# Attention value products split into two groups of 64 tokens, score products issued alternately from the two row halves of the array

## The chip, the cores and the metric

One program on one core of a Trainium2 chip. The metric is the device time of the program in microseconds (us), the median of the timed runs; the profile shows one execution. Engines: PE is TensorE's matmul stream, PEld its weight loads, DVE is VectorE, ACT is ScalarE, POOL is GpSimd.

## What is computed

An encoder trunk of two layers on 256 tokens of width 1024, in float32. Each layer has a SwiGLU half-step before and after a mixer. The mixer of layer 0 pools over time, that of layer 1 is attention in a band with sinks; beside either, 4 heads attend to a memory of 256 rows. Cut to what the change touches:

```python
CHUNK, HEAD_DIM, WINDOW_CHUNKS = 64, 64, 2
# layer 1, per chunk of 64 queries: keys of this chunk and of the one before it (128)
logits = einsum('bcqkgd,bcskd->bckgqs', qc, kb) * d ** -0.5
logits = where(valid, logits, -1e30)          # the first chunk has no chunk before it
p = softmax(concatenate([logits, sink], -1), -1)[..., :-1]
out = einsum('bckgqs,bcskd->bcqkgd', p, vb)   # 12 heads, 4 key/value heads
# both layers, 4 heads over the 256 memory rows
logits = einsum('bshd,bmhd->bhsm', q, k) * HEAD_DIM ** -0.5
out = einsum('bhsm,bmhd->bshd', softmax(logits, -1), v)
h = h + concatenate([y_mix, y_mem], -1) @ w_out
```

## The kernel before

The 256 tokens are two tiles `t` of 128. Dense products (lines 1568 to 1571, 1615 to 1617, 1702 to 1706) split each float32 operand into a high and a low part and multiply three times: `w_hi` is made by ACT (L662), `w_lo` by DVE (L1027), both from weights that stream in. Every engine has its own program in a fixed order, written by hand; engines wait for each other through counting semaphores (`score_done`, `max_ready`, `probs_ready`, `pT_ready`, `o_done`, `o_ready` and others). PE's program is one long row of dense products; the attention is cut into eight rounds whose steps are hung between the dense products by hooks (`first_scores`, `first_values`, `part_00` and so on).

```python
ROUNDS = [("mem", 0, 0, MEMH, 2 * P), ("mem", 1, 0, MEMH, 2 * P),
          ("band", 0, 0, 8, P), ("band", 1, 0, 8, P), ("band", 0, 8, 4, P), ("mem", 0, 0, MEMH, 2 * P),
          ("band", 1, 8, 4, P), ("mem", 1, 0, MEMH, 2 * P)]
```

An entry is kind, token tile t, first head, number of heads, number of keys. Rounds 0 and 1 belong to layer 0 (near 230 to 255 us), rounds 2 to 7 to layer 1 (near 680 to 735 us). The steps of a round r:

- PE `scores(r)`: a head's dimension is 64, so an operand occupies partitions 0 to 63 (w = 0, even heads) or 64 to 127 (w = 1, odd heads); w also picks one of two PSUM banks. `slots(r)` lists all heads of w = 0 first, then those of w = 1. Memory rounds use L1802, band rounds of tile 0 L1806, band rounds of tile 1 three products per head (L1809 and L1810 for its first 64 tokens, L1811 for its last 64).
- DVE `maxima(r)` (L1324 to L1334): the mask and the row maxima. ACT `exponentials(r)` (L883, L885).
- PE `turn_probs(r)` (L1821): transposes. DVE `probs_copy(r)` (L1346): two copies into `pT`, one for each w; each releases half of the next step.
- PE `values(r)`: memory rounds L1834 (two products per head, added up in PSUM), band rounds of tile 0 L1840, each with all 128 tokens as columns of the array. Band rounds of tile 1 (rounds 3 and 6) already have two products per head, for tokens 0 to 63 (L1842) and 64 to 127 (L1843), since these see different keys; they write PSUM partitions 0 to 63 and 64 to 127.
- DVE `output(r)` (L1357) divides; PE `turn_y` (L1526) transposes the result for the output product, ACT `split` (L703) and DVE `split` (L1065) make its high and low part.

What stands behind the rounds in the programs matters too: on PE in layer 0 `pool_products` (L1865) behind `values(0)` waits for ACT's copies of the pooled sums (L952), and the output product (L1615) behind `values(1)` waits for DVE's `split` of Y0 (L1065). On ACT the cast of a weight unit (L662) follows `exponentials(2)`. On DVE `maxima(3)`, the low part of that unit (L1027), `kv_copy` (L1226) and `head_sums` come before `probs_copy(2)`; and behind `maxima(6)` stand one low part (L1027) and then `output(5)`, for which PE's `turn_y(1, 0, 1)` waits.

Of the kernel before, what the change touches and what calls it, by code (L numbers as in the profile page):

```python
# [14 lines left out]
P = 128  # L15
D = 1024
S = 256
# [5 lines left out]
HD = 64  # L23
MIXER = 768
NHA = MIXER // HD
KVH = 4
GQA = NHA // KVH
# [5 lines left out]
CHUNK = 64  # L33
# [105 lines left out]
LAYER_ROUNDS = [(0, 2), (2, 8)]  # L139
# [34 lines left out]
def encoder_kernel(nc, a, out):  # L174

    with ExitStack() as ctx:
        def sb(name, shape, dt=F32):
            return ctx.enter_context(nc.sbuf_tensor(name, shape, dt))

        def sem(name):  # L180
            return ctx.enter_context(nc.semaphore(name))
# [42 lines left out]
        v_mixed = sb("v_mixed", [P, KVH * HD])  # L224
# [86 lines left out]
        score_done = sem("score_done")  # L311
# [4 lines left out]
        o_done = sem("o_done")  # L316
# [96 lines left out]
        def slots(r):  # L413

            kind, t, h0, nh, width = ROUNDS[r]
            return [(w * (nh // 2) + q, w, q, 2 * q + w) for w in range(2) for q in range(nh // 2)]

        def score_view(r):

            kind, t, h0, nh, width = ROUNDS[r]  # L420
            bank = ROUND_BANK[r]
            return ps[:, bank:bank + 2, 0:nh // 2 * width].rearrange("p w (q k) -> p w q k", k=width)

        def scale_view(r):
# [16 lines left out]
        def by_half(x):  # L441

            return x.rearrange("p (q w) -> p w q", w=2)
# [568 lines left out]
        def _(dve):  # L1012
            step_count = [0]

            def link(ins):

                step_count[0] += 1
                ins.then_inc(dve_step, 1)
                dve.wait_ge(dve_step, step_count[0])
# [295 lines left out]
            def maxima(r):  # L1315

                kind, t, h0, nh, width = ROUNDS[r]
                mx, neg = row_max[:, r % 2, 0:nh], neg_max[:, r % 2, 0:nh]
                scale_of = by_half(scale_view(r))
                dve.wait_ge(score_done, r + 1)  # L1320
                if r >= 2:
                    dve.wait_ge(probs_ready, 2 * (r - 1))
                if (kind, t) == ("band", 0):
                    link(nc.vector.memset(score_view(r)[0:CHUNK, :, :, CHUNK:P], NEG_INF))  # L1324
                link(nc.vector.tensor_reduce(slot_order(mx), score_view(r), AX.X, ALU.max))
                dve.wait_ge(head_scaled, scaled_by(r))
                if kind == "band":
                    s = by_half(sinks[:, h0:h0 + nh])
                    link(nc.vector.tensor_tensor(slot_order(mx), slot_order(mx), scale_of, ALU.mult))
                    link(nc.vector.tensor_tensor(slot_order(mx), slot_order(mx), s, ALU.max))  # L1330
                    nc.vector.tensor_tensor(slot_order(sink_p[:, r % 2, 0:nh]), s, slot_order(mx), ALU.subtract)
                    nc.vector.tensor_scalar(neg, mx, -1.0, None, ALU.mult).then_inc(max_ready, 1)
                else:
                    nc.vector.scalar_tensor_tensor(out=slot_order(neg), in0=slot_order(mx), scalar=-1.0, in1=scale_of,  # L1334
                                                   op0=ALU.mult, op1=ALU.mult).then_inc(max_ready, 1)

            def probs_copy(r):

                kind, t, h0, nh, width = ROUNDS[r]
                dn = den[:, r % 2, 0:nh]  # L1340
                if r >= 2:
                    dve.wait_ge(o_done, r - 1)
                part = nh * width // 2
                for b in range(2):
                    dve.wait_ge(probs_turned, 2 * r + b + 1)
                    nc.vector.tensor_copy(pT[:, r % 2, b * part:(b + 1) * part],  # L1346
                                          ps[:, ROUND_BANK[r] + b, 0:part]).then_inc(pT_ready, 1)
                dve.wait_ge(probs_ready, 2 * r + 2)
                if kind == "band":
                    link(nc.vector.tensor_tensor(dn, dn, sink_p[:, r % 2, 0:nh], ALU.add))  # L1350
                link(nc.vector.reciprocal(dn, dn))

            def output(r):
                kind, t, h0, nh, width = ROUNDS[r]
# [166 lines left out]
        def _(pe):  # L1521
# [270 lines left out]
            def scores(r):  # L1792
                kind, t, h0, nh, width = ROUNDS[r]
                dst = score_view(r)
                if r >= 2:
                    pe.wait_ge(o_ready, r - 1)
                    pe.wait_ge(probs_ready, 2 * (r - 1))
                for _, w, q, head in slots(r):
                    rows = slice(w * HD, (w + 1) * HD)
                    if kind == "mem":  # L1800
                        qs = mqT[rows, q, :] if r < LAYER_ROUNDS[0][1] else qT[rows, NHA // 2 + q, :]
                        mm = pe.matmul(dst[:, w, q, :], qs[:, t * P:(t + 1) * P], mkT[rows, q, :], start=True, stop=True)  # L1802
                        continue
                    qs, ks = qT[rows, (h0 + head) // 2, :], kT[rows, (h0 + head) // GQA, :]
                    if t == 0:
                        mm = pe.matmul(dst[:, w, q, :], qs[:, 0:P], ks[:, 0:P], start=True, stop=True)  # L1806
                    else:

                        pe.matmul(dst[0:CHUNK, w, q, 0:CHUNK], qs[:, P:P + CHUNK], ks[:, P:P + CHUNK], start=True, stop=True)  # L1809
                        pe.matmul(dst[0:CHUNK, w, q, CHUNK:P], qs[:, P:P + CHUNK], ks[:, CHUNK:P], start=True, stop=True)  # L1810
                        mm = pe.matmul(dst[CHUNK:P, w, q, :], qs[:, P + CHUNK:S], ks[:, P:S], start=True, stop=True)  # L1811
                mm.then_inc(score_done, 1)

            def turn_probs(r):
                kind, t, h0, nh, width = ROUNDS[r]
# [8 lines left out]
            def values(r):  # L1824
                kind, t, h0, nh, width = ROUNDS[r]
                for n, w, q, head in slots(r):
                    if q == 0:
                        pe.wait_ge(pT_ready, 2 * r + w + 1)
                    dst = ps[:, ROUND_BANK[r], head * HD:(head + 1) * HD]
                    if kind == "mem":  # L1830
                        v = mkv_sb[:, :, 256 + head * HD:256 + (head + 1) * HD]
                        for b in range(2):
                            j = (2 * n + b) * P
                            mm = pe.matmul(dst, pT[:, r % 2, j:j + P], v[:, b, :], start=(b == 0), stop=(b == 1))  # L1834
                        continue
                    g = (h0 + head) // GQA * HD
                    v = kv_sb[:, t, 256 + g:256 + g + HD]
                    turned_probs = pT[:, r % 2, n * P:(n + 1) * P]
                    if t == 0:
                        mm = pe.matmul(dst, turned_probs, v, start=True, stop=True)  # L1840
                    else:
                        pe.matmul(dst[0:CHUNK, :], turned_probs[:, 0:CHUNK], v_mixed[:, g:g + HD], start=True, stop=True)  # L1842
                        mm = pe.matmul(dst[CHUNK:P, :], turned_probs[:, CHUNK:P], v, start=True, stop=True)  # L1843
                mm.then_inc(o_done, 1)

            def turn_y(l, t, b):
                turn(f"Y{l}", ycat, t, b)
# [252 lines left out]
```

## Time and profile before

| | |
|---|---|
| timed runs | 935.15, 934.63, 934.32 us; median 934.63 us |
| profiled execution | 935.0 us, its span 933.2 us |
| PE busy | 925.1 us, 99% of the span |
| PE loading weights | 786.1 us, 84% |
| DVE, ACT, POOL busy | 68%, 54%, 5% |
| granted TensorE clock | 1.00 of full speed over the span |
| HBM | 178 GB/s over the span |

A row of the timeline begins with the start and the length in us; `xN` counts instructions merged into it; brackets name the idle time of that engine before it and what ended it. A float32 product of the attention appears as two instructions, called passes below: the eight products of round 2's values are x16. Matmuls are pipelined, so the length of one (0.2 to 0.5 us) is not the distance to the next.

### The profile page before, as it was taken

What the parts mean: (1) busy time and instruction counts of PE and PEld (TensorE: products, weight loads), DVE (VectorE), ACT (ScalarE), POOL (GpSimd) and SP (SyncE); (2) the same over time, 40 slices, a digit from 0 to 9 for tenths busy, and PEclk for the clock granted to TensorE, in tenths of its full rate; (3) what the DMA queues carried; (4) which work ended last, traced back from release to release, by engine and by line L of the source; (5) the groups of instructions that cost most, each with busy time, mean ns of one, the idle gap of its engine ahead of it and who ended that gap; (6) DMA issues with size and microseconds to landing.
All of it is one profiled execution on the core that took longest, in us unless ns stands there. A gap on an engine that the chain in (4) does not pass through costs nothing.

```text
span 933.2 us, 15026 instructions
## 1 busy us (share of the span) xinstructions
PE 925.1 (99%) x5041; PEld 786.1 (84%) x5041; DVE 630.3 (68%) x963; ACT 499.4 (54%) x746; POOL 50.5 (5%) x82
## 2 busy tenths in 40 slices
PE   8999999999999999999999999999999999999998
PEld 6788888888888888888888888888888888888887
DVE  5866566686567857566778866666877776675664
ACT  5744454464645545454464545446676555454542
POOL 2020120003000000000000000000221000000000
PEclk9999999999999999999999999999999999999999
DMA  8877556546136755656446765655433267555551
GB/s 272 273 220 230 192 178 203 181 146 215 46 99 216 220 187 184 198 168 216 136 153 208 219 196 170 221 183 181 144 127 114 72 218 228 182 183 191 170 176 45
DMA packets 136866, 167.02 MB, mean 179 GB/s; under 512 B 10776, under 2 KB 101632, under 8 KB 136832
## 3 DMA queue, kind: packets, MB, share of 16 engines
q1 hardware_dynamic: 135472, 164.67, 54.8%
q0 software_dynamic: 1184, 1.83, 0.8%
q8 instruction: 20, 0.33, 0.1%
q14 instruction: 14, 0.11, 0.0%
q10 hardware_dynamic: 176, 0.07, 0.0%
HBM read 165.48 MB, written 1.05 MB: 178 GB/s over the span
## 4 chain that ended last, share of the span: by engine, by line
PE 97%; DVE 1%; DMA 1%; SPq 0%; ACT 0%; issue 0%; ACTq 0%
PE ps L1568 30%; PE ps L1569 18%; PE ps L1706 8%; PE ps L1704 8%; PE ps L1702 8%; PE ps L1615 5%; PE ps L1617 5%; PE ps L1616 5%; PE ps L1571 4%; PE ps L1526 2%; PE ps L1834 1%; PE ps L1821 1%; DMA w_raw<-in_ffn_w_gate_up_dram 1%; PE ps L1865 1%; PE ps L1802 0%; PE ps L1854 0%
## 5 line engine op out<-in xcount | busy, mean ns | idle before, releaser
L1568 PE MATMUL ps<-mainT,w_hi 128*128 128x512 f32 (+1 forms) x1260 | 439.7, 393 | 2.4 <-DVE w_lo L1027 2.1
L1569 PE MATMUL ps<-mainT,w_lo 128*128 128x256 f32 (+1 forms) x1436 | 385.1, 278 | 0.0
L1027 DVE TENSOR_TENSOR w_lo<-w_raw,w_hi 128x1024 fp32r<-128x1024 f32 x296 | 350.1, 1220 | 45.0 <-ACT w_hi L662 44.4
L662 ACT CAST w_hi<-w_raw 128x1024 fp32r<-128x1024 f32 x296 | 298.9, 1047 | 25.4 <-PE ps L1571 11.5
L1568 PEld LDWEIGHTS ps<-mainT,w_hi 128*128 128x128 f32 x1260 | 236.3, 188 | 54.5 <-DVE w_lo L1027 3.2
L1569 PEld LDWEIGHTS ps<-mainT,w_lo 128*128 128x128 f32 x1436 | 271.1, 189 | 7.2
L715 ACT COPY gate_up_f<-ps 128x512 f32<-128x512 f32 x88 | 51.1, 581 | 113.1 <-PE ps L1571 107.6
L1111 DVE TENSOR_TENSOR gate_up_f<-ps,gate_up_f 128x256 f32<-128x256 f32 x88 | 37.3, 424 | 106.0 <-ACT gate_up_f L715 106.0
L1706 PE MATMUL ps<-w_hi,actT_lo 128*128 128x512 f32 x320 | 98.9, 390 | 0.0
L1704 PE MATMUL ps<-w_lo,actT_hi 128*128 128x512 f32 x320 | 98.9, 390 | 0.0
L1702 PE MATMUL ps<-w_hi,actT_hi 128*128 128x512 f32 x320 | 98.6, 389 | 0.0
L721 ACT ACTIVATE gate_up_f<-gate_up_f 128x256 f32<-128x256 f32 x88 | 36.8, 418 | 104.6 <-DVE gate_up_f L1118 104.6
L1128 DVE TENSOR_TENSOR actT_lo<-gate_up_f,actT_hi 128x512 fp32r<-128x512 f32 x40 | 27.7, 692 | 66.9 <-ACT actT_hi L733 66.9
L1706 PEld LDWEIGHTS ps<-w_hi,actT_lo 128*128 128x128 f32 x320 | 60.1, 188 | 12.9
L1704 PEld LDWEIGHTS ps<-w_lo,actT_hi 128*128 128x128 f32 x320 | 60.1, 188 | 12.6
L1702 PEld LDWEIGHTS ps<-w_hi,actT_hi 128*128 128x128 f32 x320 | 60.0, 188 | 11.4
L733 ACT CAST actT_hi<-gate_up_f 128x512 fp32r<-128x512 f32 x40 | 24.9, 622 | 78.4 <-PE ps L1706 73.9
L1571 PE MATMUL ps<-mainT,w_hi 128*128 128x512 f32 x176 | 65.7, 396 | 0.0
L1122 DVE SCALAR_TENSOR_TENSOR gate_up_f<-gate_up_f 128x256 f32<-128x256 f32 x88 | 37.1, 421 | 22.7 <-ACT gate_up_f L721 22.7
L1118 DVE TENSOR_TENSOR gate_up_f<-gate_up_f,pT 128x256 f32<-128x256 f32 x88 | 36.5, 415 | 0.3 <-issue 0.2
L1571 PEld LDWEIGHTS ps<-mainT,w_hi 128*128 128x128 f32 x176 | 33.2, 188 | 4.1
L1113 DVE TENSOR_TENSOR gate_up_f<-ps,gate_up_f 128x256 f32<-128x256 f32 x88 | 36.4, 414 | 0.0
(205 smaller groups left out, 820.6 us busy)
## 6 DMA issues: line engine op xcount, KB each, us to landing
w_raw<-in_ffn_w_gate_up_dram SPq DMA_DIRECT2D x352, 256.0 KB, 3.8
w_raw<-in_ffn_w_down_dram SPq DMA_DIRECT2D x176, 256.0 KB, 3.4
w_raw<-in_w_in_dram SPq DMA_DIRECT2D x32, 256.0 KB, 3.3
w_raw<-in_w_out_dram SPq DMA_DIRECT2D x32, 256.0 KB, 3.3
w_raw<-in_w_mem_kv_dram SPq DMA_DIRECT2D x16, 256.0 KB, 3.2
w_raw<-in_w_kv_dram SPq DMA_DIRECT2D x8, 256.0 KB, 3.7
ycat<-in_mem_dram SPq DMA_DIRECT2D x1, 1024.0 KB, 7.8
out_dram<-h SPq DMA_DIRECT2D x4, 256.0 KB, 2.0
```

Of the source, the lines that this page charges most:

```text
L662: ins = nc.scalar.copy(half(w_hi[s], b), half(w_raw[s], b))
L715: nc.scalar.copy(gate_up_f[:, :, fb, :], ps[:, GU_BANK + 2 * fb:GU_BANK + 2 * fb + 2, S:2 * S]).then_inc(parts_copied, 1)
L1027: ins = nc.vector.tensor_tensor(half(w_lo[s], b), half(w_raw[s], b), half(w_hi[s], b).bitcast(F32), ALU.subtract)
L1568: pe.matmul(dst[:, :, tokens], wh, both[:, k, :, tokens], start=start, stop=False)
L1569: mm = pe.matmul(dst[:, 0, tokens], wl, both[:, k, 0, tokens], start=False, stop=False)
L1571: mm = pe.matmul(dst[:, :, tokens], wh, both[:, k, :, tokens], start=False, stop=True)
L1615: pe.matmul(dst, x_hi, wh, start=start, stop=False)
L1616: pe.matmul(dst, x_hi, wl, start=False, stop=False)
L1617: return pe.matmul(dst, x_lo, wh, start=False, stop=stop)
L1702: pe.matmul(dst[n], xh, wh[n], start=first and fc == 0, stop=False)
L1704: pe.matmul(dst[n], xh, wl[n], start=False, stop=False)
L1706: mm = pe.matmul(dst[n], xl, wh[n], start=False, stop=False)
```

## The change

Values: every round now multiplies tokens 0 to 63 and tokens 64 to 127 separately, as rounds 3 and 6 did; each half writes its own 64 PSUM partitions. Scores: for each pair of heads the product of w = 0 and that of w = 1 stand next to each other; in tile 1 the order within a pair is first tokens with own chunk, last tokens, first tokens with the chunk before. `score_done` and `o_done` now count twice a round, once for each of the two last products, and their waits on DVE follow.

```diff
                 scale_of = by_half(scale_view(r))
-                dve.wait_ge(score_done, r + 1)
+                dve.wait_ge(score_done, 2 * (r + 1))
...
-                dve.wait_ge(o_done, r + 1)
+                dve.wait_ge(o_done, 2 * (r + 1))
...
-                for _, w, q, head in slots(r):
-                    rows = slice(w * HD, (w + 1) * HD)
+                for q in range(nh // 2):
+
                     if kind == "mem":
-                        qs = mqT[rows, q, :] if r < LAYER_ROUNDS[0][1] else qT[rows, NHA // 2 + q, :]
-                        mm = pe.matmul(dst[:, w, q, :], qs[:, t * P:(t + 1) * P], mkT[rows, q, :], start=True, stop=True)
+                        for w in range(2):
+                            rows = slice(w * HD, (w + 1) * HD)
+                            qs = mqT[rows, q, :] if r < LAYER_ROUNDS[0][1] else qT[rows, NHA // 2 + q, :]
+                            mm = pe.matmul(dst[:, w, q, :], qs[:, t * P:(t + 1) * P], mkT[rows, q, :], start=True, stop=True)
+                            if q == nh // 2 - 1:
+                                mm.then_inc(score_done, 1)
                         continue
...
+                    for to, qs, ks in pair:
+                        pe.matmul(to[0:CHUNK, 0:CHUNK], qs[:, P:P + CHUNK], ks[:, P:P + CHUNK], start=True, stop=True)
+                    for to, qs, ks in pair:
+                        pe.matmul(to[CHUNK:P, :], qs[:, P + CHUNK:S], ks[:, P:S], start=True, stop=True)
+                    for to, qs, ks in pair:
+                        mm = pe.matmul(to[0:CHUNK, CHUNK:P], qs[:, P:P + CHUNK], ks[:, CHUNK:P], start=True, stop=True)
...
                         for b in range(2):
                             j = (2 * n + b) * P
-                            mm = pe.matmul(dst, pT[:, r % 2, j:j + P], v[:, b, :], start=(b == 0), stop=(b == 1))
+                            for i in range(2):
+                                tokens = slice(i * CHUNK, (i + 1) * CHUNK)
+                                mm = pe.matmul(dst[tokens, :], pT[:, r % 2, j + i * CHUNK:j + (i + 1) * CHUNK], v[:, b, :],
+                                               start=(b == 0), stop=(b == 1))
...
-                    if t == 0:
-                        mm = pe.matmul(dst, turned_probs, v, start=True, stop=True)
-                    else:
-                        pe.matmul(dst[0:CHUNK, :], turned_probs[:, 0:CHUNK], v_mixed[:, g:g + HD], start=True, stop=True)
-                        mm = pe.matmul(dst[CHUNK:P, :], turned_probs[:, CHUNK:P], v, start=True, stop=True)
+                    early = pe.matmul(dst[0:CHUNK, :], turned_probs[:, 0:CHUNK], v if t == 0 else v_mixed[:, g:g + HD],
+                                      start=True, stop=True)
+                    late = pe.matmul(dst[CHUNK:P, :], turned_probs[:, CHUNK:P], v, start=True, stop=True)
```

Only PE's row changes; DVE's and ACT's stand as before. On PE, where the scores of round 3 begin (behind a dense product of the memory's keys and values), a row before was, for each head, the first tokens' two products and the last tokens' one:

```order
L1617 MATMUL ps<-w_hi,sideT_lo 128x512
L1809 MATMUL ps<-kT,shared 64x64
L1810 MATMUL ps<-kT,shared 64x64
L1811 MATMUL ps<-kT,shared 64x128
L1809 MATMUL ps<-kT,shared 64x64
```

At the same place now (L1820 is the old L1809, L1822 the old L1811, L1824 the old L1810; x2 are the even and the odd head):

```order
L1617 MATMUL ps<-w_hi,sideT_lo 128x512
L1820 MATMUL ps<-kT,shared 64x64 x2
L1822 MATMUL ps<-kT,shared 64x128 x2
L1824 MATMUL ps<-kT,shared 64x64 x2
L1820 MATMUL ps<-kT,shared 64x64 x2
```

The number of products is the same; heads of the two row halves now alternate. On PE, the values of round 2, between dense products of the last projection, before:

```order
L1616 MATMUL ps<-w_lo,mainT 128x512
L1617 MATMUL ps<-w_hi,mainT 128x512
L1840 MATMUL ps<-kv_sb,pT 128x64 x8
L1615 MATMUL ps<-w_hi,mainT 128x512
L1616 MATMUL ps<-w_lo,mainT 128x512
```

and now, where the pair repeats eight times:

```order
L1616 MATMUL ps<-w_lo,mainT 128x512
L1617 MATMUL ps<-w_hi,mainT 128x512
L1859 MATMUL ps<-kv_sb,pT 64x64
L1861 MATMUL ps<-kv_sb,pT 64x64
L1859 MATMUL ps<-kv_sb,pT 64x64
```

Eight products of 128 tokens became sixteen of 64, at the same place. On PE, the values of memory round 1, between the transposes of the pooled result and the output product:

```order
 L1526 MATMUL ps<-ident,ycat 128x128 x12
-L1834 MATMUL ps<-mkv_sb,pT 128x64 x8
+L1851 MATMUL ps<-mkv_sb,pT 64x64 x16
 L1615 MATMUL ps<-w_hi,yT_hi 128x512
 L1616 MATMUL ps<-w_lo,yT_hi 128x512
```

Here too the count doubles and the neighbours stay.

## Rows read from the trace of the kernel before

**Rows 1.** Part 1 of the page: busy us (share of the span) and instructions of each engine.
```profile
PE 925.1 (99%) x5041; PEld 786.1 (84%) x5041; DVE 630.3 (68%) x963; ACT 499.4 (54%) x746; POOL 50.5 (5%) x82
```

**Rows 2.** Stretches: length, busy of PE, PEld, DVE, ACT, POOL; clock, DMA share, GB/s.
```profile
20.00:30.00 10.00, 7.83 (x41) 6.00 (x41) 7.73 (x14) 7.19 (x12) 0.00 (x0) 1.00 0.92 313
...
680.00:740.00 60.00, 59.99 (x442) 48.81 (x441) 45.01 (x93) 37.23 (x97) 7.08 (x7) 1.00 0.33 106
```

**Rows 3.** Timeline of PE: values of rounds 2, 3 and 5, with dense products beside them.
```profile
695.24 0.40 PE L1617 MATMUL ps<-w_hi,mainT 128*128 128x512 f32 x1
695.48 1.89 PE L1840 MATMUL ps<-kv_sb,pT 128*128 128x64 f32 x16
...
697.49 0.39 PE L1616 MATMUL ps<-w_lo,mainT 128*128 128x512 f32 x1
...
702.23 0.40 PE L1617 MATMUL ps<-w_hi,mainT 128*128 128x512 f32 x1
702.56 0.27 PE L1842 MATMUL ps<-v_mixed,pT 128*64 128x64 f32 x1
...
703.98 0.39 PE L1616 MATMUL ps<-w_lo,mainT 128*128 128x512 f32 x1
...
720.24 1.89 PE L1834 MATMUL ps<-mkv_sb,pT 128*128 128x64 f32 x16
```

**Rows 4.** Timeline of PE: scores of rounds 2 and 4.
```profile
681.12 1.71 PE L1806 MATMUL ps<-kT,shared 64*128 64x128 f32 x16
...
707.48 0.72 PE L1806 MATMUL ps<-kT,shared 64*128 64x128 f32 x8
```

**Rows 5.** A stretch of L1802 alone, scores of round 5: PE busy (instructions), clock, DMA.
```profile
709.00:709.10 0.10, 0.07 (x2) 1.00 0.64 225
```

**Rows 6.** Timeline of PE: scores of rounds 3 and 6, their first and last passes.
```profile
685.70 0.27 PE L1809 MATMUL ps<-kT,shared 64*64 64x64 f32 x1
...
685.81 0.22 PE L1809 MATMUL ps<-kT,shared 64*64 64x64 f32 x1
685.87 0.22 PE L1810 MATMUL ps<-kT,shared 64*64 64x64 f32 x1
...
687.38 0.22 PE L1810 MATMUL ps<-kT,shared 64*64 64x64 f32 x1
...
718.50 0.27 PE L1809 MATMUL ps<-kT,shared 64*64 64x64 f32 x1
...
719.25 0.22 PE L1810 MATMUL ps<-kT,shared 64*64 64x64 f32 x1
```

**Rows 7.** Timelines of ACT, PE and DVE in layer 0, behind rounds 0 and 1.
```profile
244.03 0.42 ACT L952 COPY kT<-ps 96x256 f32<-96x256 f32 x1
...
244.90 2.82 PE L1865 MATMUL ps<-shared,kv_sb 96*128 96x192 f32 x16
...
253.06 1.29 DVE L1065 TENSOR_TENSOR yT_lo<-ps,yT_hi 128x512 fp32r<-128x512 f32 x2
...
254.20 0.48 PE L1615 MATMUL ps<-w_hi,yT_hi 128*128 128x512 f32 x1
```

**Rows 8.** Timelines of DVE, ACT and PE in layer 1.
```profile
683.00 0.48 DVE L1324 MEMSET ps<- 64x512 f32 x1 [1.73 <-PE ps L1806]
...
685.47 0.21 ACT L883 ACTIVATE sink_p<-sink_p 128x8 f32<-128x8 f32 x1 [4.13 <-DVE neg_max L1332]
...
690.17 2.36 DVE L1027 TENSOR_TENSOR w_lo<-w_raw,w_hi 128x1024 fp32r<-128x1024 f32 x2 [0.57 <-ACT w_hi L662]
...
694.56 1.28 DVE L1346 COPY pT<-ps 128x512 f32<-128x512 f32 x2
...
720.87 1.22 DVE L1027 TENSOR_TENSOR w_lo<-w_raw,w_hi 128x1024 fp32r<-128x1024 f32 x1
...
722.17 0.42 DVE L1357 TENSOR_TENSOR ycat<-ps,den 128x256 f32<-128x256 f32 x1
...
722.72 0.60 PE L1526 MATMUL ps<-ident,ycat 128*128 128x128 f32 x4
```

More of the change, by code:

```diff
@@ L1341, in probs_copy @@
                 if r >= 2:
-                    dve.wait_ge(o_done, r - 1)
+                    dve.wait_ge(o_done, 2 * (r - 1))
                 part = nh * width // 2
@@ L1797, in scores @@
                     pe.wait_ge(probs_ready, 2 * (r - 1))
-                for _, w, q, head in slots(r):
-                    rows = slice(w * HD, (w + 1) * HD)
+                for q in range(nh // 2):
                     if kind == "mem":
-                        qs = mqT[rows, q, :] if r < LAYER_ROUNDS[0][1] else qT[rows, NHA // 2 + q, :]
-                        mm = pe.matmul(dst[:, w, q, :], qs[:, t * P:(t + 1) * P], mkT[rows, q, :], start=True, stop=True)
-                        continue
-                    qs, ks = qT[rows, (h0 + head) // 2, :], kT[rows, (h0 + head) // GQA, :]
-                    if t == 0:
-                        mm = pe.matmul(dst[:, w, q, :], qs[:, 0:P], ks[:, 0:P], start=True, stop=True)
-                    else:
-                        pe.matmul(dst[0:CHUNK, w, q, 0:CHUNK], qs[:, P:P + CHUNK], ks[:, P:P + CHUNK], start=True, stop=True)
-                        pe.matmul(dst[0:CHUNK, w, q, CHUNK:P], qs[:, P:P + CHUNK], ks[:, CHUNK:P], start=True, stop=True)
-                        mm = pe.matmul(dst[CHUNK:P, w, q, :], qs[:, P + CHUNK:S], ks[:, P:S], start=True, stop=True)
@@ L1812, in scores @@
-                mm.then_inc(score_done, 1)
+                        for w in range(2):
[4 more added lines that the diff above has]
+                                mm.then_inc(score_done, 1)
+                        continue
@@ new lines, in scores @@
+                    pair = []
+                    for w in range(2):
+                        rows = slice(w * HD, (w + 1) * HD)
+                        head = h0 + 2 * q + w
+                        pair.append((dst[:, w, q, :], qT[rows, head // 2, :], kT[rows, head // GQA, :]))
+                    if t == 0:
+                        for to, qs, ks in pair:
+                            mm = pe.matmul(to, qs[:, 0:P], ks[:, 0:P], start=True, stop=True)
+                            if q == nh // 2 - 1:
+                                mm.then_inc(score_done, 1)
+                        continue
@@ new lines, in scores @@
+                    for to, qs, ks in pair:
+                        pe.matmul(to[0:CHUNK, 0:CHUNK], qs[:, P:P + CHUNK], ks[:, P:P + CHUNK], start=True, stop=True)
+                    for to, qs, ks in pair:
+                        pe.matmul(to[CHUNK:P, :], qs[:, P + CHUNK:S], ks[:, P:S], start=True, stop=True)
+                    for to, qs, ks in pair:
+                        mm = pe.matmul(to[0:CHUNK, CHUNK:P], qs[:, P:P + CHUNK], ks[:, CHUNK:P], start=True, stop=True)
+                        if q == nh // 2 - 1:
+                            mm.then_inc(score_done, 1)
@@ L1826, in values @@
                 for n, w, q, head in slots(r):
+                    last = n == nh - 1
                     if q == 0:
@@ L1833, in values @@
                             j = (2 * n + b) * P
-                            mm = pe.matmul(dst, pT[:, r % 2, j:j + P], v[:, b, :], start=(b == 0), stop=(b == 1))
+                            for i in range(2):
+                                tokens = slice(i * CHUNK, (i + 1) * CHUNK)
+                                mm = pe.matmul(dst[tokens, :], pT[:, r % 2, j + i * CHUNK:j + (i + 1) * CHUNK], v[:, b, :],
+                                               start=(b == 0), stop=(b == 1))
+                                if last and b == 1:
+                                    mm.then_inc(o_done, 1)
                         continue
@@ L1838, in values @@
                     turned_probs = pT[:, r % 2, n * P:(n + 1) * P]
-                    if t == 0:
-                        mm = pe.matmul(dst, turned_probs, v, start=True, stop=True)
-                    else:
-                        pe.matmul(dst[0:CHUNK, :], turned_probs[:, 0:CHUNK], v_mixed[:, g:g + HD], start=True, stop=True)
-                        mm = pe.matmul(dst[CHUNK:P, :], turned_probs[:, CHUNK:P], v, start=True, stop=True)
-                mm.then_inc(o_done, 1)
+                    early = pe.matmul(dst[0:CHUNK, :], turned_probs[:, 0:CHUNK], v if t == 0 else v_mixed[:, g:g + HD],
+                                      start=True, stop=True)
+                    late = pe.matmul(dst[CHUNK:P, :], turned_probs[:, CHUNK:P], v, start=True, stop=True)
+                    if last:
+                        early.then_inc(o_done, 1)
+                        late.then_inc(o_done, 1)
             def turn_y(l, t, b):
```

## The prediction, made before the changed kernel ran

> **What bounds the kernel now.** I read the busy shares first: PE is busy 925.1 us, 99% of the span [rows 1]. The attention rounds sit inside that: in the 60 us from 680 to 740 PE is busy 59.99 [rows 2]. So a PE pass less in a round is time gained, as long as what PE waits for next comes earlier too. I therefore read two things: PE's own timeline round by round, for what a round costs, and DVE's and ACT's timelines for how late their results come before PE asks. The sum is made against the profiled execution, 935.0 us with a span of 933.2; the median of the three runs, 934.63, is 0.4 below, and I subtract the sum from the median.
>
> **Values, the price of a round.** The trace holds both forms. Round 2 is unsplit with eight heads: from the start of the dense product ahead of it (695.24) to the second dense product behind it (697.49) pass 2.25 us. Round 3 is split, also with eight heads, between the same kinds of neighbours: 702.23 to 703.98, 1.75 us [rows 3]. So a split round of eight heads is 0.50 us cheaper, with the cost of going from 128 columns to 64 and back inside the figure. Counted from its first pass (695.48 and 702.56) it takes 2.01 and 1.42 us, 0.59 less: the split form loses about 0.1 us at its entry. A memory round has 16 passes as well and runs as long as round 2, 1.89 us (720.24 against 695.48) [rows 3], so I give it the same 0.50. This touches memory rounds 0, 1, 5 and 7 and band round 2. Round 4 has half the passes and the same edges. Unsplit passes follow each other at (1.89 - 0.27) / 15 = 0.11 us, split pairs at 0.06 (685.81 to 685.87, the same width) [rows 3, 6]; eight passes fewer than in round 2 at 0.05 each leave 0.50 - 0.40 = 0.10 us. Rounds 3 and 6 don't change. On PE alone: 5 x 0.50 + 0.10 = 2.6 us.
>
> **Scores.** The program of before lists all heads of w = 0 first, yet the halves already overlap in part. In round 4 (two heads in each half) eight passes take 0.72 us; one after another they would take at least 7 x 0.11 + 0.27 = 1.04 [rows 4]. In memory round 5 two passes of L1802 start in the first 0.1 us [rows 5], far closer than passes of one half. So PE looks past two waiting products, and in rounds of four heads that is all there is: rounds 0, 1, 4, 5 and 7 gain nothing from alternating, and I cost that edit there at zero.
>
> With eight heads it sees only the last of the first half. Alternating, round 2 is round 4 with four more passes in each half: 0.72 + 4 x 0.11 = 1.16 us instead of 1.71 [rows 4], 0.55 less. In tile 1 the first tokens' products of one row half are the longest stream: 16 passes in round 3, the first two 0.11 apart and the others 0.06, 0.11 + 14 x 0.06 = 0.95 us from the first start to the last, against 685.70 to 687.38 = 1.68 now: 0.73 less. Round 6 has 8 such passes: 0.11 + 6 x 0.06 = 0.47 against 719.25 - 718.50 = 0.75: 0.28 less [rows 6]. Bounds for these three: nothing, and the 1.56 us together.
>
> The Trainium skill has a rule that would change this: the page "TensorE: Matmul & The Clock Gate", in "Part 3: Packing small matmuls", says that matmuls start and end strictly in program order. This trace disagrees, by the two passes in 0.1 us of rows 5: the second cannot be of the first half. By the rule the rounds of four heads would still be halved by alternating; by the row they would not, and the row decides. The rule is kept as a rival.
>
> **What the increments cost.** There are 16 more of them, two for one in each round. No row prices one; from the end of DVE's result to PE's first pass behind it, 722.17 + 0.42 to 722.72 [rows 8], 0.13 us pass in all, so an increment costs between nothing and 0.13 where somebody waits; I take nothing, since DVE is late at most of these places for other reasons. The same page of the Trainium skill, "TensorE: Matmul & The Clock Gate", under "The cost: per-tile semaphore tail", gives 26 ns for one more increment; with three places where the wait is tight the sum would by that estimate be 0.08 us smaller, and no run here shows it.
>
> **Where PE meets the next wait.** If nothing waited, the sum would be 2.6 + 1.56 = 4.16 us. Four results come too late for that. I add the 0.13 us from the end of a result to PE's pass.
>
> *Round 0.* Behind `values(0)` stand the pooled products, which need ACT's copies: these end at 244.03 + 0.42 = 244.45 and have nothing to do with the change, as the scores of rounds 0 and 1 don't move. PE starts there at 244.90 now and can start at 244.58: 0.32 us of the 0.50 remain [rows 7].
>
> *Round 1.* The output product needs the first of two DVE splits, ended at 253.06 + 0.69 = 253.75 (the pair takes 1.29); PE's start moves from 254.20 to 253.88, 0.32 [rows 7]. Layer 0 in all: 0.64 us, which every later stage keeps, as PE doesn't wait between the layers.
>
> *Rounds 2 and 3.* DVE's mask of round 2 waits for PE's scores (1.73 us), ACT's exponentials wait for DVE (4.13), DVE's next low part waits for ACT's cast behind these exponentials (0.57), and `probs_copy(2)` ends this chain at 694.56 [rows 8]. The whole chain thus moves with the 0.55 of round 2's scores and with nothing of round 3's. The first copy ends at about 695.20, then at 694.65; PE's values can begin at 694.78 instead of 695.48, 0.70 earlier, while PE without that wait would be there 1.28 earlier. Round 3's 0.73 us are lost here, about 0.58 as an idle PE. From its first pass the round gains 0.59. Behind it PE is 0.70 + 0.59 = 1.29 ahead.
>
> *Rounds 4 to 6.* Round 4 adds 0.10 and round 6's scores 0.28: 1.67. Then round 5's values take 0.50 less, but PE's `turn_y(1, 0, 1)` at 722.72 needs `output(5)`. DVE's low part ends at 720.87 + 1.22 = 722.09 and `output(5)` starts at 722.17 [rows 8]; the low part follows round 6's maxima, which follow PE's scores, so it moves by 1.67, and `output(5)` can close the 0.08. PE goes on 1.75 ahead; about 0.4 of the 0.50 is lost.
>
> *Round 7.* Its values take 0.50 less, and what follows (output, transpose, the halves of Y1) starts from PE's own work: 2.25 us at the end of the rounds.
>
> **Sum:** 0.64 + 2.25 = 2.9 us. 935.0 becomes 932.1 for a profiled run, the median 934.63 becomes **931.7**. A measurement of this kernel can tell about 0.2%, 1.87 us, from no change: faster means below 932.76, slower above 936.50.
>
> **Rivals.**
> - *Nothing waits:* the results come earlier than I think, and the whole 4.16 stay: 930.5. For it: PE shows no wait between 680 and 740. Against: the copies of layer 0 and DVE's chain have ends in the trace.
> - *Alternating gives nothing* (the array doesn't serve four groups of 64 by 64 at once, or PE's look-ahead already does what can be done). Then DVE's copy doesn't move: layer 1 gains 0.50 in round 2, 0.10, 0.08 at `output(5)`, 0.50 in round 7, together 1.2, and with layer 0 1.8 us: 932.8. For it: no row has all four groups busy for long. Against: rows 4 and 5.
> - *Memory rounds don't gain:* their two products of a head add up in PSUM, and no split row of before does that. Rounds 0, 1, 5, 7 give nothing: 1.7 us are left, 932.9; with their edges lost as well (0.27 each, the 0.77 of sixteen passes at 0.05 less the 0.50) 934.0. I put it at 933.4. Against: unsplit, adding up cost nothing (1.89 both).
> - *Strict order:* PE starts its products in the order of the program only, so that the two halves don't overlap yet and alternating halves the five rounds of four heads too. With round 4's 0.72 us as the least, 5 x 0.36 = 1.8 us more than my sum, 929.9. Rows 5 speak against it. This is the rule of the Trainium skill weighed above, from "TensorE: Matmul & The Clock Gate".
> - *The clock falls, slower:* PE now stands idle about 0.6 us before round 2's values and 0.4 before `turn_y(1, 0, 1)`. If the granted clock fell from 2.4 to 1.2 GHz there, each us of work would take one more. It decides above 2.9 + 1.87 = 4.8 us of work at the lower level; 10 us would give 941.7. Against: from 20 to 30 us PE was idle 2.17 of 10 us and the clock stayed 1.00 [rows 2].
>
> **How the numbers follow.** My forecast 0.58, with its own range 931.0 to 932.3; nothing waits 0.14; alternating gives nothing 0.14 (its 932.8 lies on the bound: 0.10 faster, 0.04 same); memory rounds 0.08, no change; strict order 0.02; clock 0.04. Faster 0.83, same 0.13, slower 0.04. The range goes from 930.4, where nothing waits, to 933.2, past the alternating rival, and leaves out the two ends and most of the memory rival, 0.1 to 0.15.
>
> **What the new profile would show.** Values of round 2: thirty-two passes in pairs 0.06 apart, first to next dense product about 1.1 us. Scores of round 2 near 1.16 us, of round 4 and of the memory rounds unchanged. PE idle about 0.6 us before round 2's values, released by DVE's copy, and again before `turn_y(1, 0, 1)`; the pooled products waiting for ACT. Clock 1.00 all along. I am wrong if split memory rounds keep a distance of 0.11, if DVE's copy doesn't move with round 2's scores, or if PE shows new idle time behind 740 us.

## The result and the profile after

The changed kernel takes 931.94 us (median of ten runs, 931.52 to 932.52), the kernel before 934.65 in the ten runs beside it (934.25 to 935.15): 2.71 us less, ratio 0.9970 with a 95% interval of 0.9962 to 0.9977. The forecast was 931.7. The gain is clear of the 1.87 us (0.2%) below which the text on record calls a difference not to be told.

The gain can't be read from the busy shares. Part 1 of the page of the changed kernel has PE at 99% as before [rows 1], with 88 matmul records more and 3.8 us less busy time:

```profile
PE 921.3 (99%) x5129; PEld 780.1 (84%) x5129; DVE 630.3 (68%) x963; ACT 499.6 (54%) x746; POOL 50.5 (5%) x82
```

To place it I measured one stretch of PE's timeline in every kernel: from the first memory score of layer 0 to the first dense product behind the attention of layer 1 (L1568). The kernel before:

```profile
230.37 1.14 PE L1802 MATMUL ps<-mkT,mqT 64*128 64x256 f32 x8
...
744.91 0.28 PE L1568 MATMUL ps<-mainT,w_hi 128*128 128x256 f32 x1
```

PE's timeline of the changed kernel (the scores' L1806 is now L1815, L1802 is L1804, L1810 is L1824; the values' L1834 is L1851, L1840 and L1842 are L1859; the pooled products' L1865 is L1885):

```profile
230.19 1.13 PE L1804 MATMUL ps<-mkT,mqT 64*128 64x256 f32 x8
...
243.05 1.15 PE L1851 MATMUL ps<-mkv_sb,pT 128*64 128x64 f32 x32
244.33 2.87 PE L1885 MATMUL ps<-shared,kv_sb 96*128 96x192 f32 x16
...
251.91 1.25 PE L1851 MATMUL ps<-mkv_sb,pT 128*64 128x64 f32 x32
253.29 0.50 PE L1615 MATMUL ps<-w_hi,yT_hi 128*128 128x512 f32 x1
...
680.16 1.16 PE L1815 MATMUL ps<-kT,shared 64*128 64x128 f32 x16
681.25 0.50 PE L1615 MATMUL ps<-w_hi,sideT_hi 128*128 128x512 f32 x1
...
685.06 0.28 PE L1824 MATMUL ps<-kT,shared 64*64 64x64 f32 x4
685.27 0.50 PE L1615 MATMUL ps<-w_hi,sideT_hi 128*128 128x512 f32 x1
...
692.87 0.39 PE L1617 MATMUL ps<-w_hi,mainT 128*128 128x512 f32 x1
...
693.90 0.24 PE L1859 MATMUL ps<-kv_sb,pT 128*64 128x64 f32 x1 [0.64 <-DVE pT L1346]
...
694.81 0.22 PE L1859 MATMUL ps<-kv_sb,pT 128*64 128x64 f32 x1
...
694.87 0.22 PE L1859 MATMUL ps<-kv_sb,pT 128*64 128x64 f32 x1
...
695.03 0.50 PE L1615 MATMUL ps<-w_hi,mainT 128*128 128x512 f32 x1
695.37 0.40 PE L1616 MATMUL ps<-w_lo,mainT 128*128 128x512 f32 x1
...
705.38 0.71 PE L1815 MATMUL ps<-kT,shared 64*128 64x128 f32 x8
...
706.92 1.13 PE L1804 MATMUL ps<-mkT,shared 64*128 64x256 f32 x8
...
717.81 1.15 PE L1851 MATMUL ps<-mkv_sb,pT 128*64 128x64 f32 x32
...
720.01 0.66 PE L1526 MATMUL ps<-ident,ycat 128*128 128x128 f32 x4 [0.16 <-DVE ycat L1357]
...
741.75 0.28 PE L1568 MATMUL ps<-mainT,w_hi 128*128 128x256 f32 x1
```

The stretch took 744.91 - 230.37 = 514.54 us and takes 741.75 - 230.19 = 511.56, 2.98 less. It begins 0.18 earlier in this execution, which comes from the start of the program and is no work of the change. Layer 0 gives 0.73: from the first score to the output product 254.20 - 230.37 = 23.83 [rows 7] against 253.29 - 230.19 = 23.10. Nearly all of the rest is layer 1, from round 2's scores on: 744.91 - 681.12 = 63.79 against 741.75 - 680.16 = 61.59, 2.20 less. There round 2's scores took 1.71 us before [rows 4] and take 1.16 now, and round 2's values come in pairs 0.06 apart, but behind an idle 0.64. The row of memory round 5's values, 1.89 us long before [rows 3], is 1.15 long. The scores of the rounds of four heads stay: 0.71 us (0.72 in rows 4).

Within this stretch, the view of PE's waits shows two places where PE now waits for what it did not wait for before:

```profile
PE ps L1859 <- DVE pT L1346: 0.6, 1, 0.6
...
PE ps L1526 <- DVE ycat L1357: 0.2, 1, 0.2
```

The first wait ends with DVE's copy of round 2's turned probabilities. That copy started 694.56 - 681.12 = 13.44 us behind the start of round 2's scores [rows 8] and now starts 693.08 - 680.16 = 12.92 behind it, 0.52 earlier:

```profile
693.08 1.28 DVE L1346 COPY pT<-ps 128x512 f32<-128x512 f32 x2
```

The two waits expected in layer 0 leave no idle row. But from round 0's first pass to the pooled products pass 244.33 - 243.05 = 1.28 us, where memory round 5 needs 1.08 to the dense product behind it, and PE starts there 0.05 after the end of ACT's last copy (244.28). What they cost is read from the orders below.

PE's idle time did not lower its clock here. By stretches of the changed kernel (columns as in rows 2; PE busy 5.36 and 5.84 of 6 us, then the granted clock, 1.00 of full speed, 2.4 GHz):

```profile
690.00:696.00 6.00, 5.36 (x55) 4.39 (x54) 5.29 (x10) 5.11 (x18) 1.83 (x2) 1.00 0.50 175
716.00:722.00 6.00, 5.84 (x77) 4.07 (x77) 4.11 (x11) 3.26 (x11) 0.00 (x0) 1.00 0.51 143
```

### The profile page after: what moved, and what is told of

Its sections match the earlier page's. It is cut to its first block, busy times and chain, and to the rows that moved or that the text cites. A ratio compares the mean times of both kernels' runs of the same rounds, so it can differ in the third digit from the quotient of the medians.

```text
span 930.0 us, 15202 instructions
## 1 busy us (share of the span) xinstructions
PE 921.3 (99%) x5129; PEld 780.1 (84%) x5129; DVE 630.3 (68%) x963; ACT 499.6 (54%) x746; POOL 50.5 (5%) x82
## 4 chain that ended last, share of the span: by engine, by line
PE 94%; DVE 3%; ACT 1%; DMA 1%; issue 1%; SPq 0%; ACTq 0%
PE ps L1568 30%; PE ps L1569 18%; PE ps L1706 8%; PE ps L1704 8%; PE ps L1702 8%; PE ps L1615 5%; PE ps L1617 5%; PE ps L1616 5%; PE ps L1571 4%; PE ps L1526 1%; DVE w_lo L1027 1%; ACT probs L885 1%; PE ps L1885 1%; DMA h<-in_x_dram 1%; PE ps L1835 0%
## 5 line engine op out<-in xcount | busy, mean ns | idle before, releaser
L1568 PE MATMUL ps<-mainT,w_hi 128*128 128x512 f32 (+1 forms) x1260 | 439.7, 393 | 2.4 <-DVE w_lo L1027 2.1
L1568 PEld LDWEIGHTS ps<-mainT,w_hi 128*128 128x128 f32 x1260 | 236.3, 188 | 54.5 <-DVE w_lo L1027 3.2
```

Source lines behind the costliest of these rows:

```text
L1568: pe.matmul(dst[:, :, tokens], wh, both[:, k, :, tokens], start=start, stop=False)
```

## The experiments

Theory: PE's passes became cheaper by more than 4 us, and four results that other engines deliver too late for the earlier PE hold a part back. Rivals: a pass saved on PE is time saved; alternating the scores does nothing; splitting as such, not the order, is the gain.

All kernels were timed beside the kernel before. The stretch is the one read above, from each kernel's trace; the differences are to the kernel before of the same call, or to 514.54.

| kernel | median us | less than before | ratio, 95% interval | stretch us | less than before |
|---|---|---|---|---|---|
| the changed kernel | 931.94 | 2.71 | 0.9970 (0.9962 to 0.9977) | 511.56 | 2.98 |
| values only | 932.86 | 1.96 | 0.9976 (0.9966 to 0.9986) | 512.66 | 1.88 |
| scores only | 933.97 | 0.85 | 0.9990 (0.9981 to 0.9999) | 513.70 | 0.84 |
| round 3's scores old | 932.14 | 2.68 | 0.9968 (0.9955 to 0.9980) | 511.82 | 2.72 |
| reordered | 930.87 | 3.95 | 0.9956 (0.9943 to 0.9970) | 510.74 | 3.80 |
| cast first | 930.96 | 3.94 | 0.9958 (0.9944 to 0.9971) | 510.87 | 3.67 |
| reordered, one edit more | 930.13 | 4.77 | 0.9948 (0.9934 to 0.9962) | 509.80 | 4.74 |
| that order, without the change | 934.60 | 0.30 | 0.9997 (0.9988 to 1.0006) | 514.19 | 0.35 |
| memory halves apart | 934.18 | 0.72 | 0.9992 (0.9983 to 1.0001) | 513.83 | 0.71 |
| by one head | 931.89 | 2.95 | 0.9968 (0.9956 to 0.9980) | 511.67 | 2.87 |
| by two heads | 932.64 | 2.20 | 0.9979 (0.9970 to 0.9988) | 512.25 | 2.29 |

The intervals reach 0.7 to 1.3 us to either side, so differences of some tenths between two kernels are read from the stretch, which agrees with the times within 0.3 us in every row.

**Each half of the change alone.** Values only takes back `scores`:

```diff
-                for q in range(nh // 2):          # both row halves in turn
+                for _, w, q, head in slots(r):    # all heads of w = 0, then of w = 1
...
-                dve.wait_ge(score_done, 2 * (r + 1))
+                dve.wait_ge(score_done, r + 1)
```

> The changed kernel with the scores issued in the old order (all heads of one half, then the other). My theory: the two edits are worth more together than the sum of their parts would say of each, because DVE's copy of round 2's turned probabilities sets when round 2's values start, and only the scores move it. Without the alternation layer 0 keeps its 0.7 us, round 2's values keep 0.5, `output(5)` lets through 0.1 to 0.2, round 7 keeps 0.5: about 1.8 to 2.0 us less than the kernel before, 932.7 to 932.9; PE is not idle before round 2's values. Rival (alternating does nothing): as the changed kernel, 931.9, and the scores of round 2 take 1.16 us in the old order too. Rival (PE's own sum, nothing gated): 2.6 us less, 932.05.

Scores only is the kernel before with the new `scores` and the new wait.

> The kernel before with only the alternating scores. My theory: round 2's scores take 1.16 us instead of 1.71, round 3's about 0.75 us less, round 6's about 0.28 less; the copy of round 2's turned probabilities moves by 0.55 to 0.7 alone, so that PE idles some 0.6 us before round 2's values and round 3's saving is lost; with round 6 about 0.9 to 1.0 us less in all, 933.6 to 933.8. The scores of the rounds of four heads stay at 0.7 and 1.1 us. Rival (nothing gated): 1.56 us less, 933.1. Rival (strict program order, so that the rounds of four heads were not overlapped): 3.4 us less, 931.3.

PE's timeline of values only, at round 2's scores and values:

```profile
680.32 1.71 PE L1806 MATMUL ps<-kT,shared 64*128 64x128 f32 x16
...
694.44 0.40 PE L1617 MATMUL ps<-w_hi,mainT 128*128 128x512 f32 x1
694.76 0.27 PE L1845 MATMUL ps<-kv_sb,pT 128*64 128x64 f32 x1
...
695.84 0.50 PE L1615 MATMUL ps<-w_hi,mainT 128*128 128x512 f32 x1
```

and of scores only, with the scores of rounds 4 and 5 behind it:

```profile
680.89 1.16 PE L1815 MATMUL ps<-kT,shared 64*128 64x128 f32 x16
...
694.64 1.97 PE L1854 MATMUL ps<-kv_sb,pT 128*128 128x64 f32 x16 [0.64 <-DVE pT L1346]
...
706.72 0.71 PE L1815 MATMUL ps<-kT,shared 64*128 64x128 f32 x8
...
708.26 1.14 PE L1804 MATMUL ps<-mkT,shared 64*128 64x256 f32 x8
```

With the old scores they take 1.71 us, and the values start 0.32 after the dense product ahead of them, without a wait. With the new scores 1.16 us, and PE waits 0.64 for DVE's copy, although the values are the old ones. So it is the scores, not the values, that run PE into this wait. The values alone give 1.96 (1.8 to 2.0 expected), the scores alone 0.85 (0.9 to 1.0 expected, a little too much). By the stretch it is 1.88 and 0.84, together 2.72, against 2.98 for both: more together than apart, as expected, but only by 0.26. The rivals without any waits (2.6 for the values, 1.56 for the scores) are 0.6 to 0.7 off. The strict order (3.4 for the scores) is out: rounds of four heads keep 0.71 and 1.14.

**The largest saving of the scores taken back.** In round 3 alone the products go in the order of `slots` again.

```diff
+                if r == 3:
+                    for n, w, q, head in slots(r):
...
+                    return
```

> The changed kernel with round 3's scores alone in the old order: the largest single saving of the scores is given back. My theory: it was lost to the wait for DVE's copy anyway, so the time stays within 0.2 us of the changed kernel (931.9), the last score of round 3 ends about 0.75 later and the idle 0.64 us before round 2's values is gone, or below 0.1. Rival (a pass saved on PE is time saved): 0.75 us slower than the changed kernel, 932.7, with the idle time before round 2's values still there.

PE's timeline at the end of round 3's scores and at round 2's values:

```profile
686.53 0.50 PE L1615 MATMUL ps<-w_hi,sideT_hi 128*128 128x512 f32 x1
...
694.20 0.40 PE L1617 MATMUL ps<-w_hi,mainT 128*128 128x512 f32 x1
694.52 0.27 PE L1869 MATMUL ps<-kv_sb,pT 128*64 128x64 f32 x1
```

From the start of round 2's scores (680.62) to the dense product behind round 3's is 5.91 us, against 685.27 - 680.16 = 5.11 in the changed kernel: 0.80 us are given back. The idle 0.64 is gone, and the dense product behind round 2's values starts only 0.12 later, both counted from the start of round 2's scores (695.61 - 680.62 against 695.03 - 680.16). The time is the same: ratios 0.9968 and 0.9970. A PE saving of 0.8 us was worth about 0.25 us at most (511.82 against 511.56).

**The waits taken away by order.** The output does not change; only the order of steps on three engines does.

```diff
# PE, layer 0
             values(0)
+            turn_probs(1)
             pool_products(0)
             pool_products(1)
-            turn_probs(1)
# DVE, layer 0
             output(0)
+            probs_copy(1)
             pool_output(0)
             pool_output(1)
-            probs_copy(1)
# ACT, layer 1
-            exponentials(2)
             high_unit("z1b", 1)
+            exponentials(2)
# DVE, layer 1
             maxima(2)
-            maxima(3)
             low_unit("z1b", 1)
+            maxima(3)
...
             maxima(6)
-            low_unit("out1", 2, (1,))
             output(5)
+            low_unit("out1", 2, (1,))
```

> The changed kernel with the places at which PE waits taken away by order alone: in layer 0 PE turns round 1's probabilities before the pooled products and DVE copies them before the pooled output; in layer 1 ACT's second high part goes before the exponentials of round 2 and DVE's low part before the maxima of round 3, and `output(5)` goes before the second low part of out1. My theory (the part of PE's sum that the change doesn't bring is held by these gates): idle time before round 2's values (0.64) and before `turn_y(1, 0, 1)` (0.16) gone, layer 0 0.2 to 0.4 earlier, so 0.8 to 1.2 us below the changed kernel, 930.7 to 931.1. Rival (the next result in the row is as late, the wait only moves): within 0.3 us of the changed kernel. Rival (the parts put back are late for the dense products that need them): slower than the changed kernel.

PE's timeline:

```profile
251.72 0.66 PE L1526 MATMUL ps<-ident,ycat 128*128 128x128 f32 x4 [0.61 <-DVE ycat L1410]
...
692.99 0.39 PE L1617 MATMUL ps<-w_hi,mainT 128*128 128x512 f32 x1
693.30 0.27 PE L1859 MATMUL ps<-kv_sb,pT 128*64 128x64 f32 x1
```

In layer 1 neither wait is left: the values start 0.31 behind the dense product ahead of them, and layer 1 takes 740.73 - 680.27 = 60.46 us, 1.13 less than in the changed kernel and more than the idle 0.80 of its rows. In layer 0 I was wrong: instead of 0.2 to 0.4 shorter it became 0.30 us longer, since PE's third transpose of Y0 now waits 0.61 us for DVE's second pooled output (L1410), which the moved transposes had covered. The total, 0.82 less than the changed kernel by the stretch, lies in the expected range only because the two misses cancel.

The wait before round 2's values by itself, with only the edits of ACT and DVE between rounds 2 and 3:

> The changed kernel with one place reordered alone: ACT's second high part of z1b goes ahead of the exponentials of round 2, and DVE's low part ahead of the maxima of round 3, so that DVE's copy of round 2's turned probabilities no longer follows a cast that stands behind these exponentials. My theory (this chain, and not PE, sets when round 2's values start): the idle 0.64 us before them falls below 0.1, everything behind is 0.6 to 0.8 earlier, 931.2 to 931.4. Rival (the exponentials come later by the cast, about 1 us, and PE waits for them instead, at the transposes of the probabilities): unchanged or slower, 931.9 or more.

PE's timeline, and DVE's with the copy that PE waited for:

```profile
692.81 0.39 PE L1617 MATMUL ps<-w_hi,mainT 128*128 128x512 f32 x1
693.13 0.27 PE L1859 MATMUL ps<-kv_sb,pT 128*64 128x64 f32 x1
```

```profile
690.82 1.29 DVE L1346 COPY pT<-ps 128x512 f32<-128x512 f32 x2 [0.73 <-PE ps L1835]
```

The copy starts at 690.82 and now waits for PE's transposes; in the changed kernel it started at 693.08, behind other work of DVE. PE's wait is gone, and the stretch is 0.69 shorter (0.6 to 0.8 expected). By the medians the gain over the kernel before grew by more, from 2.71 to 3.94 us, but the interval of the latter reaches down to 2.7, so I take the 0.69. From here to the reordered kernel layer 1 gets shorter by another 740.98 - 680.10 - 60.46 = 0.42 us, and the one edit of layer 1 between the two is `output(5)` ahead of the low part. So 0.42 us is what the wait of `turn_y(1, 0, 1)` cost.

**One edit more, and the same order without the change.** In layer 0 `values(1)` goes ahead of the transpose that waited.

```diff
+            values(1)
             pe.wait_ge(pool_y_ready, NT * GROUPS)
             turn_y(0, 1, 0)
-            values(1)
```

> The kernel with all the reordered places, and one edit more in layer 0: round 1's values go ahead of the last transpose of Y0, which in the run before waited 0.61 us for DVE's second pooled output. My theory: that wait is covered by the 1.1 us of values, the layer 0 part is then 0.5 to 0.7 earlier than in the reordered kernel, and the whole kernel takes 930.1 to 930.4, near the 930.5 of PE's own sum with nothing waiting (4.16 us below the kernel before). Rival (the first split of Y0 is late for the output product, so the wait moves there): within 0.2 us of the reordered kernel, 930.9.

> The kernel before, without the change, with all the same reordered places. My theory: PE doesn't wait at these places in the kernel before, so the order is worth nothing there, 934.3 to 934.8; it only pays once the change has made PE earlier. Rival (the order is a gain of its own): 1 to 1.8 us less than the kernel before, 933.0 to 933.7.

PE's timeline of the changed kernel in this order, in layer 0 and at round 2's values:

```profile
251.35 1.15 PE L1851 MATMUL ps<-mkv_sb,pT 128*64 128x64 f32 x32
252.44 0.66 PE L1526 MATMUL ps<-ident,ycat 128*128 128x128 f32 x4
252.85 0.47 PE L1615 MATMUL ps<-w_hi,yT_hi 128*128 128x512 f32 x1
...
692.38 0.39 PE L1617 MATMUL ps<-w_hi,mainT 128*128 128x512 f32 x1
692.69 0.27 PE L1859 MATMUL ps<-kv_sb,pT 128*64 128x64 f32 x1
```

No wait is left at these places, and the kernel takes 930.13 us, the fastest of all: 4.77 less than before, ratio 0.9948 (0.9934 to 0.9962). The order by itself is worth 0.30 (stretch 0.35), which cannot be told from nothing by its times. So on the old order the change brings 2.98 us of the stretch, on the new one 514.19 - 509.80 = 4.39. The difference of 1.4 us is what the waits held back. Layer 0's part of it shows here too: on the new order the change takes layer 0 from 253.80 - 230.22 = 23.58 us to 252.85 - 230.31 = 22.54, 1.04 less, against 0.73 on the old one. So about 0.3 us were held in layer 0, though no row there shows PE idle.

**What makes the split values fast.** In the memory rounds all products of the first 64 tokens now come ahead of all of the second 64:

```diff
-                            for i in range(2):
-                                tokens = slice(i * CHUNK, (i + 1) * CHUNK)
...
+                    for i in range(2):
+                        tokens = slice(i * CHUNK, (i + 1) * CHUNK)
+                        for n, w, q, head in slots(r):
```

> The changed kernel with the memory rounds' values split into halves of 64 tokens as before, but all products of the first half issued ahead of all of the second, not side by side. My theory (the gain is that two halves of the array's columns work at once, and PE looks past no more than about two waiting products): 32 passes of 0.058 one after another, 1.85 us from the first to the last start where the pairs take 0.93 now; each of the four rounds 0.7 to 0.9 longer, less what the waits hide; 2.2 to 2.8 us slower than the changed kernel, 934.1 to 934.7, as if these rounds had not been changed. Rival (splitting is the gain, or PE finds the other half's products however far behind): as the changed kernel, 931.9.

Then in blocks of one head (two products of one half, two of the other) and of two heads; the loop over `i` goes around one or two heads instead of all.

> The changed kernel with the memory rounds' values issued in blocks of two products: both products of a head for the first 64 tokens, then both for the second 64, then the next head. My theory (PE looks past about two waiting products): full overlap as before the edit, the 32 passes of a round take 1.15 to 1.20 us, time as the changed kernel within 0.3 us (931.7 to 932.2). Rival (PE looks past one only): each block of two overlaps by half, 4 rounds x 0.35 us, about 1.2 us slower, 933.1.

> The same with blocks of four products (two heads of the first 64 tokens, then the same of the second). A product is two passes of 0.058 us, 0.117. My theory (PE looks past about two waiting products): of every four, two overlap with the next block; a round of 4 x 4 products takes 10 x 0.117 instead of 8 x 0.117, so 1.35 to 1.45 us instead of 1.15, four rounds with the waits 0.6 to 0.9 us slower than the changed kernel, 932.5 to 932.9. Rival (look-ahead of four products or more): as the changed kernel, 931.9. Rival (one): 1.55 to 1.6 us a round, 1.5 us slower.

Round 5's values in PE's timeline of the three, halves apart first, then by one head, then by two:

```profile
719.32 1.90 PE L1850 MATMUL ps<-mkv_sb,pT 128*64 128x64 f32 x32
```

```profile
717.90 1.20 PE L1852 MATMUL ps<-mkv_sb,pT 128*64 128x64 f32 x32
```

```profile
718.21 1.54 PE L1852 MATMUL ps<-mkv_sb,pT 128*64 128x64 f32 x32
```

Side by side a round takes 1.15 us, by one head 1.20, by two heads 1.54, apart 1.90, which is what the unsplit round took (1.89). So in the memory rounds splitting alone gives nothing; the order gives everything. By two heads I expected 1.35 to 1.45 for the round, so the time, 932.64, fell inside its range by luck. My look-ahead of two products (four passes) was one pass too large, as the starts of the passes show. Here are the passes of round 5's values that had started by two moments, halves apart (busy time, then their number in brackets), and below them those of round 2's scores in the kernel before, where eight passes of one half stand ahead of eight of the other:

```profile
719.30:720.07 0.77, 0.75 (x13) 1.00 0.66 226
719.30:720.08 0.78, 0.76 (x14) 1.00 0.65 225
```

```profile
681.10:681.67 0.57, 0.55 (x5) 1.00 1.04 187
681.10:681.68 0.58, 0.56 (x6) 1.00 1.08 191
```

Passes of one half are 0.058 us apart in these values and 0.11 in these scores, so the 14th and the 6th pass, each 0.006 behind the pass ahead (720.064 to 720.070 and 681.667 to 681.673), belong to the other half. Both times three passes of the first half still wait (16 - 13 and 8 - 5). By two heads it is the same: the next block starts beside the fifth pass of eight, 0.29 us after the block's start. So PE starts a pass ahead of up to three that wait. That gives the times: apart, the second half starts 0.75 us late and the round is 0.75 longer. By two heads the fourth block starts 3 x 0.288 = 0.86 us after the first, where side by side the second eight passes start 0.47 after the first eight: 0.40 more (0.39 measured). By one head no block has more than three passes waiting; the round took 0.05 more.

The Trainium skill, page "TensorE: Matmul & The Clock Gate", "Part 3: Packing small matmuls", says that matmuls start strictly in program order. These runs disagree. By that rule no block could start ahead of the last pass of the one before it, and blocks of four passes would start 3 passes apart, the last pass 24 passes after the first instead of 15: 9 x 0.058 = 0.52 more, an estimate of 1.67 us. Measured was 1.20.

One thing stays open for the scores: the two row halves also write two PSUM banks, so no run tells which of the two lets them overlap.

## Why the prediction was right

It was right in the time (931.7 forecast, 931.94 measured) and in the places where PE waits. Several sizes were off by up to 0.13 us, some too large and some too small; that the sum comes within 0.1 us of the stretch is in part luck. Step by step, in the profiled stretch:

- *Values, 0.50 a round:* between dense products round 2 takes 1.40 us in the run with the values alone (694.44 to 695.84), against 697.18 - 695.24 = 1.94 before: 0.54. Entry and exit were well covered by the two rows of before [rows 3]. Round 4 gave 0.10 as forecast.
- *Scores, 0.55, 0.73, 0.28 and nothing in the rounds of four heads:* measured 0.55 (from first pass to dense product, 1.64 against 1.09), about 0.79, about 0.34, and 0.01. Four groups of 64 by 64 do work at once; the numbers stand in the last section.
- *PE alone, 4.16:* the order without waits gave 4.39. The terms were small by 0.2.
- *Layer 0, 0.64:* 0.73 measured. The pooled products start 0.57 earlier, of which 0.18 is the program's start: 0.39, forecast 0.32, since PE follows ACT's copy by 0.05 us and not by the 0.13 taken. The output product: 0.34 more, forecast 0.32.
- *Rounds 2 and 3, an idle 0.58 and 1.29 gained by the end of round 2's values:* the idle is 0.64, and from round 2's scores to the second dense product behind its values PE is 697.49 - 681.12 = 16.37 against 695.37 - 680.16 = 15.21, so 1.16. The step of 1.29 was 0.13 too large: PE began its values 0.62 earlier instead of 0.70, and the round itself gave 0.54 instead of 0.59. That the chain behind round 2's scores sets this place, and that round 3's saving is lost there, is shown by taking the saving back (0.80 us of PE's work more, at most about 0.25 of time) and by taking the wait away (0.69 gained).
- *`turn_y(1, 0, 1)` waits, 1.75 ahead, about 0.4 lost:* 722.72 - 681.12 = 41.60 before, 720.01 - 680.16 = 39.85 now: 1.75. Ahead of it PE had 1.16 + 0.10 + 0.34 = 1.60 and round 5's 0.54, 2.14 in all, so 0.39 were lost. Moving `output(5)` gave back 0.42. The bracket shows only 0.16 of it as idle: the dense product ahead is drawn 0.39 us long, though without a wait the next product starts 0.23 behind its start (718.82 to 719.05 in the reordered kernel; 719.47 to 720.01 here). So a bracket is the least that such a wait costs.
- *Round 7, 0.50:* layer 1 is 2.20 shorter in all, so 0.45 came behind `turn_y(1, 0, 1)`.
- *Sum 2.9:* 2.98 in the stretch, 2.71 in the medians (by the interval 2.1 to 3.6).
- *Increments at nothing:* no run isolates them. The stretch left no cost of theirs to be seen.
- *The clock:* 1.00 around both new waits, so this rival had no case here.
- *Memory rounds don't gain:* out as well, by round 5's 1.15 us against 1.89.

One assumption behind the scores was a little wrong, without hurting the sum: "PE looks past two waiting products". Two products are four passes; the starts show three, in these scores as in the values. Rounds of four heads have only four passes in each half, so that three waiting are all there is, and the conclusion that alternating gains nothing there held (0.72 and 0.71 us).

## What to carry to other kernels

When a bound engine's work gets cheaper, ask at each place where it waits on others whether that result moves too; only the part of the saving that lies ahead of the late result's own source moves it. Here 1.4 of 4.4 us were held by four such results, and moving casts and copies, which is worth 0.3 us before the change, gave them back after it: an order tuned for the old timing should be looked at again after the change. Splitting a product into column halves paid here only where the halves stood next to each other in the program, or a few passes apart.

## What the runs showed of the hardware

- Four groups of 64 rows by 64 columns run at once, each at its full rate: round 3's 48 passes lie in 1.08 us from the first (684.19) to the dense product behind them (685.27). One after another, 32 passes of 64 moving columns at 0.058 us and 16 of 128 at 0.11 would be 3.6 us; the longest group alone, 16 passes of 64, is 0.93.
- Passes of unsplit products (128 columns, 64 moving columns) follow each other at 0.11 us, those of a half at 0.058, whether or not the other half is at work. So a round with its halves apart takes as long as an unsplit one, 1.90 and 1.89 us.
- PE reorders a little: a pass starts ahead of up to three waiting passes of the other half. Column halves show it with 13 of 16 passes started (halves apart) and 5 of 8 (by two heads), row halves with 5 of 8 (round 2's scores before).
